# Five of seven Winograd products with a 512-column moving operand

## The diff under test

One moving operand for the high and the low part.

The high and low parts of the activations and of their mixed sums are put into one tensor each, so that one access pattern reaches both. In five products (sixth, fifth, seventh, third, fourth) a step of the contraction becomes two matmuls: the high weights with both parts, 512 columns into a whole PSUM bank, and the low weights with the high part, 256 columns into the bank's first half. The two halves of the bank have to be added, so each of the five additions on VectorE that read such a bank becomes two, with a drain between them. The first and second products stay as they were.

```diff
@@ -281,8 +281,8 @@
         self.params = [Params(a) for _ in range(LAYERS)]
         self.lru_params = LruParams(a)
         self.low = a.at
-        self.h_hi = a.sb("h_hi", [P, KD, SEQ], F32R)
-        self.h_lo = a.sb("h_lo", [P, KD, SEQ], F32R)
+        self.h_both = a.sb("h_both", [P, 2, KD, SEQ], F32R)
+        self.h_hi, self.h_lo = self.h_both[:, 0, :, :], self.h_both[:, 1, :, :]
         self.ring = a.at
         self.w = Weights(nc, ctx, a)
         self.work = a.at
@@ -704,9 +704,9 @@
         self.h = nc.alloc_sbuf_tensor_at(f"h_plain_{nc.next_id()}", [P, 2, KH, HALF], F32, offset=at)
         self.sum = nc.alloc_sbuf_tensor_at(f"sum_plain_{nc.next_id()}", [P, KH, HALF], F32, offset=at + 11 * 4 * SEQ)
         s_at = a.at
-        self.s_hi = a.sb("s_hi", [P, 3, KH, HALF], F32R)
-        l_at = a.at
-        self.s_lo = a.sb("s_lo", [P, 3, KH, HALF], F32R)
+        self.s_both = a.sb("s_both", [P, 2, 3, KH, HALF], F32R)
+        l_at = s_at + a.size([P, 3, KH, HALF])
+        self.s_hi, self.s_lo = self.s_both[:, 0, :, :, :], self.s_both[:, 1, :, :, :]
         self.a_hi = nc.alloc_sbuf_tensor_at(f"a_hi_{nc.next_id()}", [P, A_RING, SEQ], F32R, offset=s_at)
         self.a_lo = nc.alloc_sbuf_tensor_at(f"a_lo_{nc.next_id()}", [P, A_RING, SEQ], F32R, offset=l_at)
         self.t_hi = a.sb("t_hi", [P, 4, KH, P], F32R)
@@ -770,6 +770,12 @@
 
         def bank(n, x):
             return ps[:, (4, 5 + 2 * (n % 2), 6)[x], 0:HALF]
+
+        def rest(n, x):
+            return ps[:, (4, 5 + 2 * (n % 2), 6)[x], HALF:SEQ]
+
+        def whole_bank(n, x):
+            return ps[:, (4, 5 + 2 * (n % 2), 6)[x], :]
 
         def quarters(b):
             return ps[:, b:b + 2, :].rearrange("p b (e f) -> p (b e) f", e=2)
@@ -841,11 +847,24 @@
                                        skip_group_check=True)
                 return mm
 
+            def product_apart(n, x, w_hi, w_lo, both, opens):
+
+                for k in range(KH):
+                    pe.matmul(whole_bank(n, x), w_hi[:, k, :], both(k), start=(opens and k == 0), stop=False, skip_group_check=True)
+                    mm = pe.matmul(bank(n, x), w_lo[:, k, :], both(k)[:, 0, :], start=False, stop=(k == KH - 1), skip_group_check=True)
+                return mm
+
             def of_h(part, chunk, tokens):
                 return lambda k: part[:, chunk + k, tokens]
 
             def of_mix(part, i):
                 return lambda k: part[:, i, k, :]
+
+            def both_of_h(chunk, tokens):
+                return lambda k: c.h_both[:, :, chunk + k, tokens]
+
+            def both_of_mix(i):
+                return lambda k: m.s_both[:, :, i, k, :]
 
             def first(n):
                 t = gate_tile(n)
@@ -857,14 +876,14 @@
 
             def sixth(n):
                 pe.wait_ge(c.pair_low.sem, qb + 4 * n + 1)
-                product(bank(n, 1), m.t_hi[:, 0], m.t_lo[:, 0], of_mix(m.s_hi, 0), of_mix(m.s_lo, 0), True).then_inc(c.partial.sem, 1)
+                product_apart(n, 1, m.t_hi[:, 0], m.t_lo[:, 0], both_of_mix(0), True).then_inc(c.partial.sem, 1)
 
             def fifth(n):
                 t = up_tile(n)
                 pe.wait_ge(c.pair_low.sem, qb + 4 * n + 2)
                 if n:
                     pe.wait_ge(*spread_at(n - 1, UP1))
-                product(bank(n, 2), high(t, 0), low(t, 0), of_h(c.h_hi, 0, LATE), of_h(c.h_lo, 0, LATE), True).then_inc(c.partial.sem, 1)
+                product_apart(n, 2, high(t, 0), low(t, 0), both_of_h(0, LATE), True).then_inc(c.partial.sem, 1)
 
             def second(n):
                 t = gate_tile(n)
@@ -874,18 +893,18 @@
             def seventh(n):
                 pe.wait_ge(*spread_at(n, SECOND))
                 pe.wait_ge(c.pair_low.sem, qb + 4 * n + 4)
-                product(bank(n, 1), m.t_hi[:, 1], m.t_lo[:, 1], of_mix(m.s_hi, 1), of_mix(m.s_lo, 1), False).then_inc(c.partial.sem, 1)
+                product_apart(n, 1, m.t_hi[:, 1], m.t_lo[:, 1], both_of_mix(1), False).then_inc(c.partial.sem, 1)
 
             def third(n):
                 t = up_tile(n)
                 pe.wait_ge(*spread_at(n, THIRD))
                 w.ready(pe, t)
-                w.used_by(product(bank(n, 2), high(t, 1), low(t, 1), of_mix(m.s_hi, 2), of_mix(m.s_lo, 2), False), t)
+                w.used_by(product_apart(n, 2, high(t, 1), low(t, 1), both_of_mix(2), False), t)
 
             def fourth_product(n):
                 f = fourth(n)
                 pe.wait_ge(*spread_at(n, UP2))
-                product(bank(n, 1), m.t_hi[:, f], m.t_lo[:, f], of_h(c.h_hi, KH, LATE), of_h(c.h_lo, KH, LATE), False)\
+                product_apart(n, 1, m.t_hi[:, f], m.t_lo[:, f], both_of_h(KH, LATE), False)\
                     .then_inc(c.partial.sem, 1)
 
             for i in range(WHOLE):
@@ -1091,7 +1110,9 @@
                 p = (WHOLE + n) % 2
                 dve.wait_ge(*last_at(n))
                 dve.drain()
-                dve.tensor_tensor(spare[:, LATE], bank(n, 1), m.first[:, n % 2, :], ALU.add)
+                dve.tensor_tensor(m.first[:, n % 2, :], bank(n, 1), m.first[:, n % 2, :], ALU.add)
+                dve.drain()
+                dve.tensor_tensor(spare[:, LATE], rest(n, 1), m.first[:, n % 2, :], ALU.add)
                 dve.drain()
                 dve.tensor_tensor(gt[:, p, LATE], spare[:, LATE], c.rstd[:, LATE], ALU.mult).then_inc(c.spread.sem, 1)
 
@@ -1142,11 +1163,15 @@
                     pair_first(n + 1)
                 dve.wait_ge(*partial_at(n, SUM2))
                 dve.wait_ge(c.first_kept.sem, fb + n + 1)
-                dve.tensor_tensor(m.second, bank(n, 1), m.first[:, n % 2, :], ALU.add).then_inc(c.spread.sem, 1)
+                dve.tensor_tensor(m.second, bank(n, 1), m.first[:, n % 2, :], ALU.add)
+                dve.drain()
+                dve.tensor_tensor(m.second, rest(n, 1), m.second, ALU.add).then_inc(c.spread.sem, 1)
                 if n < N - 1:
                     pair_second(n + 1)
                 dve.wait_ge(*partial_at(n, SUM5))
-                dve.tensor_tensor(m.third, bank(n, 2), m.first[:, n % 2, :], ALU.add).then_inc(c.spread.sem, 1)
+                dve.tensor_tensor(m.third, bank(n, 2), m.first[:, n % 2, :], ALU.add)
+                dve.drain()
+                dve.tensor_tensor(m.third, rest(n, 2), m.third, ALU.add).then_inc(c.spread.sem, 1)
                 multiply(WHOLE + n - 1)
                 if n == N - 1:
                     row_low(0)
@@ -1155,11 +1180,15 @@
                 dve.tensor_tensor(gt[:, p, EARLY], bank(n, 0), c.rstd[:, EARLY], ALU.mult).then_inc(c.spread.sem, 1)
                 dve.wait_ge(*partial_at(n, SUM7))
                 dve.drain()
-                dve.tensor_tensor(spare[:, LATE], bank(n, 1), m.third, ALU.add).then_inc(c.spread.sem, 1)
+                dve.tensor_tensor(m.third, bank(n, 1), m.third, ALU.add)
+                dve.drain()
+                dve.tensor_tensor(spare[:, LATE], rest(n, 1), m.third, ALU.add).then_inc(c.spread.sem, 1)
                 if n < N - 1:
                     pair_seventh(n + 1)
                 w.wait_used(dve, up_tile(n))
-                dve.tensor_tensor(spare[:, EARLY], bank(n, 2), m.second, ALU.add).then_inc(c.spread.sem, 1)
+                dve.tensor_tensor(m.second, bank(n, 2), m.second, ALU.add)
+                dve.drain()
+                dve.tensor_tensor(spare[:, EARLY], rest(n, 2), m.second, ALU.add).then_inc(c.spread.sem, 1)
                 dve.drain()
                 dve.tensor_tensor(up[:, p, :], spare, c.rstd[:, :], ALU.mult)
                 if beside is not None and n in (4, 7):
```

## The program it belongs to

```python
D_MODEL = 1024
SEQ = 512
D_FF = 2816

def swiglu_ffn(x, w_gate, w_up, w_down):
    return (jax.nn.silu(x @ w_gate) * (x @ w_up)) @ w_down

def first_block(x, ...):
    for l in range(DEPTH):
        x = x + 0.5 * swiglu_ffn(rms_norm(x, ffn1_norm_w[l]), ffn1_w_gate[l], ffn1_w_up[l], ffn1_w_down[l])
        x = x + hybrid_mixer(rms_norm(x, mix_norm_w[l]), l, ...)
        x = x + 0.5 * swiglu_ffn(rms_norm(x, ffn2_norm_w[l]), ffn2_w_gate[l], ffn2_w_up[l], ffn2_w_down[l])
    return x
```

## Baseline

| quantity | value |
|---|---|
| median time of three runs | 3201.06 us |
| span of the profiled execution | 3199.5 us |
| PE busy | 3149.5 us (98%), 19669 matmuls |
| PEld busy | 2730.7 us (85%) |
| DVE busy | 1742.3 us (54%), 3052 instructions |
| ACT, POOL busy | 1612.5 us (50%), 1749.0 us (55%) |
| TensorE's granted clock in the 40 slices | 9 tenths or more in every slice |
| share of line 840 (the pairs' matmuls) in the chain that ended last | 29% |
| PE busy, DVE busy from 150 to 220 us (pairs only) | 70.00 of 70.00 us, 45.97 us |
| additions of line 1158: waits of PEld on them | 1.1 us in all, 5 times |
| side work of VectorE in pair 4 of the first feed-forward layer (lines 1538, 1543) | 4.51 us and 0.48 us |

### Its profile

The page is one execution under the profiler, slowest core; times in us unless marked ns, Lnnn a source line. Parts: engine busy times, 40 slices in busy tenths (PEclk is TensorE's granted clock), DMA queues, the critical chain, the costliest instruction groups (busy, mean ns, idle before and its releaser), DMA issues.

```text
span 3199.5 us, 50495 instructions
## 1 busy us (share of the span) xinstructions
PE 3149.5 (98%) x19669; PEld 2730.7 (85%) x19669; DVE 1742.3 (54%) x3052; ACT 1612.5 (50%) x2590; POOL 1749.0 (55%) x998
## 2 busy tenths in 40 slices
PE   8999999999999999999999999999999999999998
PEld 7998887899988998887899987787877796879987
DVE  6763486476616663486476616733455434556642
ACT  6663445476526663455476524532366552456632
POOL 6884432378746885532378745553211342439852
PEclk9999999999999999999999999999999999999999
DMA  5433321233333333321233333248233531323332
GB/s 135 102 106 106 93 80 48 79 93 106 106 99 92 104 105 109 89 79 54 73 93 106 102 105 103 73 100 189 73 89 95 145 88 53 99 67 113 106 112 66
DMA packets 470650, 306.76 MB, mean 96 GB/s; under 512 B 68905, under 2 KB 442009, under 8 KB 470413
## 3 DMA queue, kind: packets, MB, share of 16 engines
q1 hardware_dynamic: 469592, 303.49, 33.8%
q10 hardware_dynamic: 820, 0.04, 0.0%
HBM read 296.85 MB, written 6.64 MB: 95 GB/s over the span
## 4 chain that ended last, share of the span: by engine, by line
PE 83%; DVE 9%; ACT 3%; issue 1%; DVEq 1%; SPq 1%; DMA 1%; POOL 0%; ACTq 0%
PE ps L840 29%; PE ps L621 14%; PE ps L3685 5%; PE ps L600 5%; PE ps L1407 4%; PE ps L3345 3%; PE ps L1790 3%; PE ps L1782 2%; PE ps L2004 2%; PE ps L2975 2%; PE ps L3652 1%; PE ps L1265 1%; PE ps L2648 1%; PE ps L3357 1%; PE ps L3388 1%
## 5 line engine op out<-in xcount | busy, mean ns | idle before, releaser
L184 POOL TENSOR_TENSOR w_lo<-w_raw,w_hi 128x1024 fp32r<-128x1024 f32 x423 | 1036.5, 2453 | 1283.0 <-ACT w_hi L176 1282.3
L176 ACT ACTIVATE w_hi<-w_raw 128x1024 fp32r<-128x1024 f32 x423 | 442.7, 1049 | 343.9 <-PE ps L621 68.0
L840 PE MATMUL ps<-h_hi,w_hi 128*128 128x256 f32 x1140 | 323.7, 284 | 3.4 <-DVE h_lo L1128 3.1
L840 PE MATMUL ps<-h_hi,w_lo 128*128 128x256 f32 x1140 | 323.3, 284 | 0.0
L840 PE MATMUL ps<-h_lo,w_hi 128*128 128x256 f32 x1140 | 323.3, 284 | 0.0
L1134 DVE TENSOR_TENSOR a_lo<-a_rows,a_hi 128x512 fp32r<-128x512 f32 x110 | 110.5, 1023 | 332.7 <-ACT a_hi L807 332.7
L621 PE MATMUL ps<-a_hi,w_hi 128*128 128x512 f32 x640 | 249.0, 389 | 0.0
L621 PE MATMUL ps<-a_lo,w_hi 128*128 128x512 f32 x640 | 249.0, 389 | 0.0
L621 PE MATMUL ps<-a_hi,w_lo 128*128 128x512 f32 x640 | 249.0, 389 | 0.0
L840 PEld LDWEIGHTS ps<-h_hi,w_hi 128*128 128x128 f32 x1140 | 219.5, 193 | 4.3 <-DVE h_lo L1128 3.5
L840 PEld LDWEIGHTS ps<-h_lo,w_hi 128*128 128x128 f32 x1140 | 219.6, 193 | 0.2
(11 more groups left out here) (592 smaller groups left out, 9257.8 us busy)
## 6 DMA issues: line engine op xcount, KB each, us to landing
w_raw<-in_w_in_dram SPq DMA_DIRECT2D x128, 512.0 KB, 3.9
w_raw<-in_ffn_w_gate_dram SPq DMA_DIRECT2D x88, 512.0 KB, 3.8
w_raw<-in_ffn_w_up_dram SPq DMA_DIRECT2D x88, 512.0 KB, 3.8
w_raw<-in_ffn_w_down_dram SPq DMA_DIRECT2D x88, 512.0 KB, 3.4
w_raw<-in_w_ffn_in_dram SPq DMA_DIRECT2D x44, 512.0 KB, 3.8
w_raw<-in_w_out_dram SPq DMA_DIRECT2D x24, 512.0 KB, 3.3
w_raw<-in_w_ffn_out_dram SPq DMA_DIRECT2D x22, 512.0 KB, 3.6
w_raw<-in_w_branch_dram SPq DMA_DIRECT2D x16, 512.0 KB, 4.0
```

Source lines behind the costliest of these rows:

```text
L176: act.activation(self.hi[:, s, :, :], self.raw[:, s, :, :], ACT.Copy).then_inc(self.halved[s], 1)
L184: pool.tensor_tensor(self.lo[:, s, :, :], self.raw[:, s, :, :], self.hi[:, s, :, :].bitcast(F32), ALU.subtract)\
L840: mm = pe.matmul(out, wt[:, k, :], x(k), start=(opens and k == 0 and i == 0), stop=(k == KH - 1 and i == 2), skip_group_check=True)
```

## A guess before measuring

TensorE was taken to set the time in the feed-forward pairs. Middle pairs -12.7 us, first pairs -1.3, last pairs +4.5 and side work +7 made about -2.5 us: 3198.5 us, range 3186 to 3211.

## Timing with the edit

Change in run time: +0.18%.

The changed kernel takes 3207.29 us (median of 17 runs, 3204.48 to 3209.12) against 3201.01 us before (17 runs, 3198.43 to 3207.02). The ratio is 1.0018 with a 95% interval of 1.0011 to 1.0024: slower by a small amount that is clear of the noise. The prediction was 3198.5 us, slightly faster.

What follows compares the result with a forecast made beforehand.

Steps and rivals of the forecast that it cites:

- VectorE's results reach the path: At the third product, three more additions delay L1149's result from 3.76 to 5.3 us after L1094 starts, so VectorE just arrives.
- The first pairs: First pair of each of the five layers: a gain, -1.3 us in all.
- The middle pairs: 85 pairs inside the layers: each gains about 0.15 us, -12.7 us in all.
- a step of two matmuls at 0.347 us: In the five changed products, 0.227 + 0.12 us replaces three matmuls of 0.36 us; a pair falls from 10.08 to 9.81 us.
- a wait of 0.12 us a pair: TensorE waiting at the third product for L1149's result, with release and an unhidden weight load; 0.12 us taken per pair.
- Last pairs and side work: Layers' last pairs wait longer on L1158, +4.5 us; two pairs with VectorE side work lose their slack, about +7 us.
- The rival that the prediction named: VectorE's loop, about 9.6 us of work, bounds pairs at 10.1 us; about 3213 us; no chance of its own given.

## Looking back

### Why the prediction was wrong

The prediction was a small gain, 3198.5 us; the change cost 6.3 us (3207.29 against 3201.01 us). The main cause is that the five second additions on VectorE cost more than the fewer matmuls give, and cost it where VectorE's results come too late for TensorE. With the matmuls of the change alone the kernel took 3189.75 us, 11.6 us less than before; with the additions alone it took 3218.76 us, 17.4 us more, though most middle pairs stayed at 10.08 us. In the changed kernel the first pairs of the layers became 3.4 us longer in all, the last pairs 5.6 us and the four pairs beside the side work 7.2 us, against 9.5 us that the other pairs gained.

- **VectorE's results reach the path.** Right in kind: the prediction said that VectorE "just reaches the path" and named the last pairs and the side work as the places that lose. With VectorE's work only put in another order, so that these results come earlier, the changed kernel fell from 3207.29 to 3197.49 us. The Trainium skill ("TensorE: Matmul & The Clock Gate", section "Architectural detail: the array is 16× 32×32, not 1× 128×128") says that VectorE's queue is strictly first in, first out, while TensorE's can pull loads of weights ahead; the trace agrees, an addition that TensorE wanted stood behind two subtractions of 2.6 us together or more in every last pair.
- **The first pairs: the step that failed.** The prediction let the first pair of each layer gain the whole 0.27 us of TensorE's time, -1.3 us in all, "the first pairs -1.3 us". They lost 3.4 us. In a first pair VectorE comes late out of the start of the layer, after a wait of 1.2 us for ScalarE's copy of a weight tile, so the margin of the middle pairs isn't there; before the change TensorE already waited there in three of the five layers, 0.14 to 0.21 us. The additions of 0.5 us apiece went onto the path: a wait of 0.72 us on the additions behind the fifth product in the first pair of every layer, and first pairs that are 0.3 to 1.0 us longer than before. With the first pairs alone in the old form, three matmuls a step and single additions, the kernel took 3200.72 us, 6.6 us less; in its trace the first pairs are 4.7 us shorter, and the 2.9 us of the next point went too.
- **A gap in VectorE's instruction stream: not foreseen.** The prediction had no term for it. VectorE stands still for 0.43 us at places that lie 128 of its instructions apart, in the last two layers once in four pairs. Where that falls between a wait and a result that is just in time, a pair takes 10.3 us in place of 9.92; eight pairs did, 2.9 us. Six drains more on VectorE at its start moved the gap and freed those eight pairs, while seven others in layers 0 and 2 became as long (3205.30 us). The kernel before was ready at that place with about 1.7 us to spare, which hid it.
- **The middle pairs: right size, wrong reason.** The prediction had a step of two matmuls at 0.347 us and a wait of 0.12 us a pair, together 0.15 us of gain. Measured was 0.16 us, without a wait: without the second additions the pairs took 9.945 us all the same. A step takes 0.355 us, not the sum of 0.227 and 0.12 us, the paces of matmuls of 512 and of 256 columns by themselves. Part of it is the alternation of 512 and 256 columns: with each product's four matmuls of 512 ahead of its four of 256 the kernel without second additions fell from 3189.75 to 3184.44 us. That the operand lies in two separate runs of 256 columns is no part: with the two parts of the mixed sums laid side by side, one run of 512 columns, the changed kernel took 3207.82 us.
- **Last pairs and side work: right in kind and near in size.** Forecast +4.5 and +7 us; the traces show +5.6 and +7.2. Put back into the old form alone, the last pairs gave 3.5 us, of which about 1.1 us are long pairs that the moved gap freed; a wait of 0.6 us stays in each, since VectorE comes late out of the pair before. The pairs beside the side work gave 5.8 us. Of their price a part is TensorE's clock: behind waits of 2.35 and 3.43 us its mean over 5 us was 0.75 and 0.50 of full speed, the 0.50 being its level of 1.2 GHz, where it stayed at 1.00 with the old form in these pairs. It is not a fixed price of such waits: with the additions alone they were 2.42 and 3.24 us, and the clock stayed at 1.00.

So the forecast of -2.5 us missed by 8.8 us: about 4.7 us at the first pairs (from -1.3 to +3.4), 2.9 us in the gap, 1.1 us in the last pairs, the rest beside the side work and in what the traces don't settle. The rival that the prediction named, VectorE's loop as the bound of all pairs, did not happen: with the new order, grouped matmuls and the old form in the first pairs and beside the side work, pairs run at 9.89 us with their second additions in place, and the kernel takes 3184.34 us, faster than both.

### What to carry to other kernels

When work moves from the bounding engine to one with idle time, read the margin of each result at its place in a repeat, and again in the first and the last repeat and where other work intrudes: the average (VectorE at 54%) said nothing of it, and the price was paid at the edges, but for 2.9 us in eight pairs where VectorE's gap fell. Before undoing such a change, move the results that are waited for ahead of work that is not urgent, and keep the old form in the few repeats without margin: here these two turned a loss of 6 us into a gain of 9 us (3192.02 us), and with the matmuls grouped and the first pairs in the old form as well it became 16 us. Take the pace of a mixed stream of matmuls from such a stream, not from the sum of two uniform ones.

### What the runs showed of the hardware

A matmul of 512 columns and one of 256, in turn, took 0.355 us a step, where uniform streams start every 0.227 and 0.12 us; grouped in fours the eight took 1.40 us and not 1.42. The Trainium skill ("TensorE: Matmul & The Clock Gate", section "Back-to-back issue gap") gives 2.5 ns over the columns at 2.4 GHz for an isolated gap, an estimate of 0.216 and 0.109 us; these fp32r streams were some 0.011 us slower each.

VectorE's gap of 0.43 us came back every 40 us, four pairs, in the last two layers, and moved with the number of instructions ahead of it. Counted over all of VectorE's instructions, drains and waits too, the 16 traces hold 173 stops of 0.38 to 0.48 us for which they show no wait, and every one stands at the same place of a block of 128 instructions, to one instruction. The Trainium skill ("Runtime: NRT & Kernel Launch", section "Instruction fetch mechanics") says that an engine's code comes in by DMA in blocks of 16 KiB and that crossing a block is mostly hidden. For VectorE the trace differs in the size. The profile has two queues of instructions, here before and then after the change (packets, MB, share):

```profile
q8 instruction: 157, 2.57, 0.3%
q14 instruction: 81, 0.66, 0.1%
...
q8 instruction: 142, 2.33, 0.3%
q14 instruction: 88, 0.72, 0.1%
```

A packet of q8 has 16.4 KB, one of q14 has 8.2 KB. The change took 3800 instructions from TensorE (matmuls and loads) and gave VectorE 950 (additions and drains): with them q8 has 15 packets less, 253 instructions a packet, and q14 has 7 more, 136 a packet, near the 128 between the stops. The gap was not hidden on VectorE here. That it is this fetch was not shown beyond its place in the stream and the size of the block.
